# Latent attention: value products in two parts, values in equal pieces, projections as three passes on split operands

### What does this kernel compute?

```python
def mla_mix(c_q, c_kv, k_r, q_norm_w, w_uq, kv_norm_w, w_ukv, cos, sin):
    q = (rms_norm(c_q, q_norm_w) @ w_uq).reshape(B, L, MLA_HEADS, dq)
    q = jnp.concatenate([q[..., :128], apply_rope(q[..., 128:], cos, sin)], axis=-1)
    kv = (rms_norm(c_kv, kv_norm_w) @ w_ukv).reshape(B, L, MLA_HEADS, 256)
    k_nope, v = kv[..., :128], kv[..., 128:]
    k = jnp.concatenate([k_nope, broadcast(apply_rope(k_r, cos, sin))], axis=-1)
    s = jnp.einsum('bqhd,bkhd->bhqk', q, k) * scale
    p = jax.nn.softmax(s, axis=-1)
    return jnp.einsum('bhqk,bkhd->bqhd', p, v)

for l in range(DEPTH):                      # 2 layers
    u = rms_norm(h, norm_w[l]) @ w_in[l]    # c_q, c_kv, k_r and the other branches
    ...
    h = h + mix @ w_out[l]
```

### What was edited?

- `head_jobs`: a value product of the first two chunks of a head is done in two steps, key tiles 0 to 4 and then 5 to 8, in the same bank; the job kn(n + 1, 2) goes from step 7 to step 6.
- The values' nine key tiles are made in pieces of 3, 3 and 3 instead of 4, 4 and 1.
- kn, qn and qr are three fp32r passes on split latents and split weights. GpSimd makes the splits: the latents' and the first head's weights in the Fourier stage, the other heads' weights in `latent_heads`.
- The high parts lie in the memory of h. In the second layer h is stored to HBM during the input products; in both layers it is loaded again after the last projection.

```diff
 def head_jobs(s):
     n, i = divmod(s, NH)
     jobs = {0: [("kn", n + 1, 0), ("kn", n + 1, 1)], 1: [("pv", n - 1, 2)], 2: [("v", n, 0), ("v", n, 1)],
-            3: [("v", n, 2), ("qr", n, 2)], 4: [("qn", n, 2), ("pv", n, 0)], 5: [("qr", n + 1, 0)],
-            6: [("qn", n + 1, 0)], 7: [("kn", n + 1, 2), ("pv", n, 1)], 8: [("qr", n + 1, 1), ("qn", n + 1, 1)]}
+            3: [("v", n, 2), ("qr", n, 2)], 4: [("qn", n, 2), ("pv_begin", n, 0)], 5: [("pv", n, 0), ("qr", n + 1, 0)],
+            6: [("qn", n + 1, 0), ("kn", n + 1, 2)], 7: [("pv_begin", n, 1)],
+            8: [("pv", n, 1), ("qr", n + 1, 1), ("qn", n + 1, 1)]}
...
-    order = [job for s in steps for job in head_jobs(s)]
+    order = [job for s in steps for job in head_jobs(s) if job[0] != "pv_begin"]
     number = {job: j for j, job in enumerate(order)}
+    number.update({("pv_begin", n, c): number["pv", n, c] for n in range(MLA_HEADS) for c in range(2)})
...
+        @block.gpsimd
+        def _(pool):
+            for n in range(1, MLA_HEADS):
+                if n >= 2:
+                    pool.wait_ge(wqk_in[n], 16)
+                for i, (w, hi, lo) in enumerate(zip(split.w_raw(n), split.w_hi(n), split.w_lo(n))):
+                    nc.gpsimd.tensor_copy(hi, w).then_inc(wqk_hi, 1)
+                    pool.wait_ge(wqk_hi, 2 * n + i - 1)
+                    nc.gpsimd.tensor_tensor(lo, w, hi.bitcast(F32), ALU.subtract).then_inc(wqk_split, 1)
...
+            sp.wait_ge(job_done, number["qn", MLA_HEADS - 1, 2] + 1)
+            for k in range(KT):
+                sp.dma_start(split.h[:, k, :], h_source(k)).then_inc(h_back, 16)
...
                 j = number[job]
-                if j >= 2:
+                begun = kind == "pv" and c < 2
+                if j >= 2 and not begun:
                     pe.wait_ge(job_saved, j - 1)
-                if kind == "kn" and c == 0 and n >= 2:
-                    pe.wait_ge(wqk_in[n], 16)
-                if kind == "pv":
+                if kind == "kn" and c == 0 and n >= 1:
+                    pe.wait_ge(wqk_split, 2 * n)
+                if kind in ("pv_begin", "pv"):
                     pe.wait_ge(turned_saved, NH * n + 3 * c + 3)
                     pe.wait_ge(job_saved, number["v", n, 2] + 1)
-                    for t in range(NH):
+                    for t in range(5 if begun else 0, 5 if kind == "pv_begin" else NH):
...
-                    for t in range(4 * c, min(4 * c + 4, NH)):
+                    for t in range(3 * c, 3 * c + 3):
...
-                    k0, src, kt = (3, CKV, 2) if kind == "kn" else (0, CQ, 3)
-                    cols = slice(128, 256) if kind == "qr" else slice(0, 128)
-                    for k in range(kt):
-                        last = nc.tensor.matmul(bank(j), wqk[n % 2][:, k0 + k, cols], slots[:, src + k, chunk(c)],
-                                                start=(k == 0), stop=(k == kt - 1))
-                last.then_inc(job_done, 1)
+                    last = split.product(bank(j), kind, n, chunk(c))
+                if kind != "pv_begin":
+                    last.then_inc(job_done, 1)
...
+            dve.wait_ge(h_back, 16 * KT)
```

More of the change, by code:

```diff
@@ L482, in input_products @@
     with core.phase(*x.SEMAPHORES, "squared", "totalled", "csums_done", "cvar_ready", "cr_ready", "c_normed",
-                    "next_in", "row_step", "counts_in0", "counts_in1") as (block, *sems):
-        squared, totalled, csums_done, cvar_ready, cr_ready, c_normed, next_in, row_step = sems[len(x.SEMAPHORES):-2]
+                    "next_in", "row_step", "h_spilled", "counts_in0", "counts_in1") as (block, *sems):
+        (squared, totalled, csums_done, cvar_ready, cr_ready, c_normed, next_in, row_step,
+         h_spilled) = sems[len(x.SEMAPHORES):-2]
         rows = InputRows(core, core.nc.vector, slots, more, row_step, sems[-2:])
@@ L497, in _ @@
             sp.dma_start(rows.counts[0], io["inv_count"][:, 0, :]).then_inc(rows.counts_in[0], 16)
-            x.sync(sp, x.n, 1)
+            for n in range(1, x.n):
+                x.sync(sp, n + 1, n)
+                if follows and n <= KT:
+                    sp.dma_start(io["h_spill"][n - 1], h[:, n - 1, :]).then_inc(h_spilled, 16)
             sp.wait_ge(next_in, 16 * len(coming))
+            if follows:
+                sp.wait_ge(h_spilled, 16 * KT)
         @block.gpsimd
@@ L1154, in rows_of, with first_block @@
     return lambda k: tensor[:, k, :]
-def first_block(core, io, h, ident, ones):
+def first_block(core, io, h, h_split, ident, ones):
     nc = core.nc
@@ L1165, in first_block @@
         with core.scope():
+            with core.scope():
+                kept_split = core.sb("kept_split", [P, F_GATE - CKV + MLA_HEADS, TP], FR)
+                wqk_split = [core.sb(f"wqk_split{b}", [P, 5, 256], FR) for b in range(2)]
             kept = core.sb("kept_slots", [P, F_GATE - CKV + MLA_HEADS, TP])
@@ L1183, in first_block @@
                 tensors = HeadTensors(core)
-                heads = partial(latent_heads, core, io, layer, slots, mix, r, wqk, ident, tensors)
+                split = LatentSplits(core, h, slots, wqk, h_split, kept_split, wqk_split)
+                h_source = (lambda k: io["h_spill"][k]) if layer else (lambda k: io["h0"][:, k, :])
+                heads = partial(latent_heads, core, io, layer, slots, mix, r, wqk, ident, tensors, split, h_source)
             with core.scope():
                 core.sb("early_slots", [P, CKV + A_GATE - F_GATE, TP])
-                fourier_and_pool(core, io, layer, slots, mix, r, vecs, tensors)
+                fourier_and_pool(core, io, layer, slots, mix, r, vecs, tensors, split)
         mix_life.close()
@@ L1197, in first_block, with __init__, raw, hi @@
     return vecs, r[:], comes_first
-def fourier_and_pool(core, io, layer, slots, mix, rope, vecs, tensors):
+class LatentSplits:
+    Q, KV = 0, 3
+    def __init__(self, core, h, slots, wqk, h_split, kept_split, wqk_split):
+        self.nc, self.h, self.slots, self.wqk = core.nc, h, slots, wqk
+        self.h_split, self.kept_split, self.wqk_split = h_split, kept_split, wqk_split
+    def raw(self, i):
+        return self.slots[:, CQ + i if i < self.KV else CKV + i - self.KV, :]
+    def hi(self, i):
+        return self.h_split[:, i, :]
+    def lo(self, i):
+        if i == self.KV:
+            return self.h_split[:, KT - 1, :]
+        return self.kept_split[:, (CQ + i if i < self.KV else KR) - CKV, :]
+    def w_raw(self, n):
+        return self.wqk[n % 2][:, 0:3, :], self.wqk[n % 2][:, 3:5, 0:128]
+    def w_hi(self, n):
+        hi = self.h_split[:, 5 + n % 2, 0:1024]
+        return (hi[:, 0:768].rearrange("p (k n) -> p k n", k=3), hi[:, 768:1024].rearrange("p (k n) -> p k n", k=2))
+    def w_lo(self, n):
+        return self.wqk_split[n % 2][:, 0:3, :], self.wqk_split[n % 2][:, 3:5, 0:128]
+    def product(self, acc, kind, n, chunk):
+        kv = kind == "kn"
+        cols = slice(128, 256) if kind == "qr" else slice(0, 128)
+        hi, lo = self.w_hi(n)[kv], self.w_lo(n)[kv]
+        first, kt = (self.KV, 2) if kv else (self.Q, 3)
+        for k in range(kt):
+            x_hi, x_lo = self.hi(first + k)[:, chunk], self.lo(first + k)[:, chunk]
+            for part, (w, x) in enumerate(((hi, x_hi), (hi, x_lo), (lo, x_hi))):
+                last = self.nc.tensor.matmul(acc, w[:, k, cols], x, start=(k == 0 and part == 0),
+                                             stop=(k == kt - 1 and part == 2))
+        return last
+def fourier_and_pool(core, io, layer, slots, mix, rope, vecs, tensors, split):
     nc = core.nc
@@ L1218, in fourier_and_pool @@
                     "pool_done", "pool_saved", "head_done", "rope_parts", "rope_in", "kr_ready",
-                    "kr_hi_done") as (block, *sems):
+                    "kr_hi_done", "kr_split", "latent_hi", "latent_lo") as (block, *sems):
         z_done, z_saved = sems[0:2]
@@ L1222, in fourier_and_pool @@
         (time_done, even_saved, spectrum_ready, pool_done, pool_saved, head_done, rope_parts,
-         rope_in, kr_ready, kr_hi_done) = sems[2 + NQ:]
+         rope_in, kr_ready, kr_hi_done, kr_split, latent_hi, latent_lo) = sems[2 + NQ:]
+        @block.gpsimd
[11 more added lines that the diff above has]
+                    .then_inc(latent_lo, 1)
+            pool.wait_ge(latent_lo, 7)
         @block.sync
@@ L1304, in _ @@
             dve.wait_ge(kr_hi_done, 2)
-            nc.vector.tensor_tensor(kr_lo[0:64], kr, kr_hi[0:64].bitcast(F32), ALU.subtract)
+            nc.vector.tensor_tensor(kr_lo[0:64], kr, kr_hi[0:64].bitcast(F32), ALU.subtract).then_inc(kr_split, 1)
             nc.vector.tensor_tensor(kr_lo[64:P], kr_hi[64:P].bitcast(F32), kr_hi[64:P].bitcast(F32), ALU.subtract)
@@ L1411, in __init__, with latent_heads @@
         self.kr_hi, self.kr_lo = core.sb("kr_hi", [P, TP], FR, 32), core.sb("kr_lo", [P, TP], FR, 32)
-def latent_heads(core, io, layer, slots, mix, rope, wqk, ident, tensors, first_tile):
```

(27 more changed lines are left out.)

### What did one profiled run look like?

One profiled execution on the slowest core, in us unless ns is written; L12 is line 12 of the kernel. 1 busy time (PEld: TensorE's weight loads), 2 busy tenths in 40 slices (PEclk: granted clock), 3 DMA queues, 4 the chain that ended last, 5 costly groups with the idle time before them and its releaser, 6 DMA issues. The chain is left out here.

```text
span 3169.2 us, 44449 instructions
## 1 busy us (share of the span) xinstructions
PE 2997.3 (95%) x18182; PEld 2558.4 (81%) x18182; DVE 2117.7 (67%) x2634; ACT 1067.5 (34%) x1555; POOL 961.7 (30%) x656
## 2 busy tenths in 40 slices
PE   7999998999999989998999898898999999999997
PEld 7997888999878888887876776666777886888875
DVE  5535765444366645998927756777957767877798
ACT  2012333201133423322012322666315453344534
POOL 2320000333100012553322532111333443454575
PEclk9999999999999999999999999999999999999998
DMA  4111000111100002433333004222533543555543
GB/s 143 45 36 43 23 1 7 62 61 47 55 9 23 1 21 67 149 117 114 103 129 125 8 35 117 75 67 71 208 131 97 189 158 119 163 166 173 163 149 120
DMA packets 114818, 284.38 MB, mean 90 GB/s; under 512 B 15238, under 2 KB 20998, under 8 KB 114600
## 3 DMA queue, kind: packets, MB, share of 16 engines
q1 hardware_dynamic: 111304, 276.83, 26.9%
q10 hardware_dynamic: 3312, 4.72, 0.4%
HBM read 239.47 MB, written 41.44 MB: 89 GB/s over the span
## 5 line engine op out<-in xcount | busy, mean ns | idle before, releaser
L4088 PE MATMUL psum<-x,w_hi 128*128 128x512 f32 x2016 | 626.9, 392 | 8.3 <-DVE x L4059 3.1
L199 POOL CAST w_hi<-w_raw 128x1024 fp32r<-128x1024 f32 x98 | 110.0, 1122 | 1554.6 <-PE psum L212 953.7
L4088 PEld LDWEIGHTS psum<-x,w_hi 128*128 128x128 f32 x2016 | 379.1, 189 | 93.0 <-issue 7.0
L4088 PE MATMUL psum<-x,w_lo 128*128 128x512 f32 x1008 | 393.5, 390 | 0.0
L3973 POOL TENSOR_TENSOR w_lo<-w_sum,w_hi 128x512 fp32r<-128x512 f32 x180 | 251.2, 1403 | 331.2 <-ACT w_hi L3967 331.2
L1061 PE MATMUL psum<-h,w_hi 128*128 128x512 f32 x1024 | 332.4, 406 | 20.2 <-PEq L126 8.5
L203 POOL TENSOR_TENSOR w_lo<-w_raw,w_hi 128x1024 fp32r<-128x1024 f32 x98 | 260.5, 2658 | 14.8 <-DVE y L1876 7.1
L1061 PEld LDWEIGHTS psum<-h,w_hi 128*128 128x128 f32 x1024 | 191.1, 193 | 70.4 <-issue 21.6
L4088 PEld LDWEIGHTS psum<-x,w_lo 128*128 128x128 f32 x1008 | 190.0, 188 | 39.9
L212 PE MATMUL psum<-hn_hi,w_hi 128*128 128x348 f32 x864 | 188.9, 327 | 18.0 <-DVE hn_lo L409 16.5
L1061 PE MATMUL psum<-h,w_lo 128*128 128x512 f32 x512 | 203.6, 398 | 0.0
(11 more groups left out here) (503 smaller groups left out, 6495.7 us busy)
## 6 DMA issues: line engine op xcount, KB each, us to landing
w_raw<-in_w_mlp SPq DMA_DIRECT2D x169, 256.0 KB, 2.9
norm_factor<-in_w_mlp SPq DMA_DIRECT2D x87, 256.0 KB, 2.8
w_raw<-in_w_mlp SPq DMA_DIRECT2D x42, 512.0 KB, 3.6
w_raw<-in_w_in SPq DMA_DIRECT2D x36, 512.0 KB, 3.6
w_raw<-in_w_gates SPq DMA_DIRECT2D x32, 512.0 KB, 4.0
gates_kept<-gate_stage SPq DMA_DIRECT2D x64, 256.0 KB, 2.2
gates<-gates_kept SPq DMA_DIRECT2D x32, 512.0 KB, 3.3
w_raw<-in_w_out SPq DMA_DIRECT2D x24, 512.0 KB, 3.7
```

Of the source, the lines that this page charges most:

```text
L199: self.core.nc.gpsimd.tensor_copy(self.hi[:, g % 2], self.raw[:, g % 2]).then_inc(self.hi_done, 1)
L4088: last = self.core.nc.tensor.matmul(out, one[:, k, :], other[:, k, :], start=(group == 0 and k == 0 and part == 0), stop=(group == second ...
```

### How fast was the old version?

| | us |
|---|---|
| median of three runs | 3171.22 |
| the profiled execution: its own time | 3170.96 |
| the profiled execution: its span | 3169.2 |
| TensorE matmuls busy in the span | 2997.3 (95%) |
| VectorE busy | 2117.7 (67%) |
| ScalarE busy | 1067.5 (34%) |
| GpSimd busy | 961.7 (30%) |
| fp32 products of the projections (L1511), busy, 384 records, 2 for each product | 121.2 |

### What was expected?

TensorE was taken to bound the attention stage: 3171 - 20 (passes) - 7 (last head filled) + 2 (splits, traffic of h) + 20 (standstills in step 8) = 3166 us, between 3140 and 3190.

### Faster or slower?

The changed kernel takes 3234.07 us (median of 4 runs, 3230.59 to 3243.54) against 3170.61 for the kernel before: a ratio of 1.02, 95% interval 1.0181 to 1.022. It was forecast at 3166 us, between 3140 and 3190.

A forecast was written before the change was run, and what follows sets the result against it.

The forecast's parts named there:

- TensorE sets the pace: Attention stage: TensorE is busy for 58.84 of 60 us in a middle stretch, so its time per head decides.
- Three passes save 20 us: Projections kn, qn, qr: three fp32r passes take 0.484 us against 0.587 per fp32 product; 192 products save 20 us.
- Filling the last head gives 7 us back: Last head, tiles 5 and 8: halved value products fill jobless tiles, returning 3 to 4 us of idling, 7 in both layers.
- qn waits 3.3 us for the bank in step 8: Tile 8, three heads a layer: TensorE stands still 3.3 us until VectorE evicts the value product; 20 us in all.
- Splits and traffic of h cost 2 us: GpSimd's splits and the DMA storing and reloading of h run beside other work; 2 us allowed for them.
- The clock only as a rival: Attention stage: lost granted clock, 2 us a standstill, counted only in the slower outcome, not in the 3166 us sum.
- the slower case: Standstills cost clock, 2 us each; GpSimd splits hold VectorE up, 5 a layer; savings half arrive: about 3195 us; slower 0.20.

### Why was the prediction wrong?

The prediction took TensorE's work per head as what decides, found 20 us saved by the passes and 7 by filling the last head, set 20 us of standstills in step 8 against them, and came to 3166 us. The kernel took 3234.07.

The step that failed is the one on the new order of the jobs. It booked the cut value product as 7 us gained and allowed for one new wait, that for the bank in step 8; the wait that a later end of the product puts on ScalarE had no term in the sum.

The main cause of the loss, worth some 52 us, is the late copy: a value product that is cut in two ends one step later, behind the next tile's scores, and until it ends, ScalarE may not copy the next turned probabilities into the same buffer. Before, the whole product stood ahead of that tile's turning and was over when the copy was due. The wait stands in ScalarE's code (for every third tile, `job_done` of the value product before it), and the prediction does not mention it. In the changed kernel ScalarE is held so 8 times a layer, 41.3 us in the first; VectorE's low part and the maximum of the next scores stand behind that copy, the exponential behind the maximum, and TensorE's next scores behind the exponential.

Three runs show it. With the value products whole again, and all else of the change kept, the kernel took 3155.81 us. With the halves kept and the late bank of step 8 avoided, by moving the job qn from step 8 to step 1, it took 3213.83. With qn moved so and each product done whole, but in the later step, it took 3246.87: the late end costs, not the cut. Of the 58 us between the first two some 6 are qn in its new place (in the first layer the distance behind step 1 is 8.81, 8.81 and 8.99 us instead of 8.04, 8.05 and 7.57, together 2.95 us); the rest, some 52 us, is the price of the late copy, with the clock that it costs. The late bank, which the prediction did name, makes the rest of the loss: with it, the kernel takes 20 us more (3234.07 against 3213.83).

The distances between the starts of the exponentials, second head of the first layer, show where it sits (worked out from the starts in the traces, us):

| kernel | tile 4 to 5 | 5 to 6 | 7 to 8 | 8 to 0 |
|---|---|---|---|---|
| before | 8.05 | 6.07 | 8.74 | 6.77 |
| changed | 10.34 | 7.52 | 10.15 | 11.40 |
| changed, value products whole | 8.02 | 6.30 | 8.02 | 6.13 |
| changed, qn moved from step 8 to step 1 | 10.32 | 6.83 | 10.25 | 6.12 |
| as that, products whole in steps 5 and 8 | 12.00 | 6.10 | 11.99 | 6.11 |
| value products whole, kn in front of step 8 | 8.02 | 6.36 | 7.79 | 11.76 |

The late copy makes 4 to 5 and 7 to 8 longer by 2.3 and 2.2 us (qn moved, against products whole); the late bank makes 8 to 0 longer by over 5 (changed against qn moved, and kn in front of step 8 against products whole).

Point by point:

- *TensorE sets the pace.* It did so before, and does with whole products: its matmuls are busy for 93 to 94% of the time between the exponentials in both, but for 85% in the changed kernel. There the chain from a turned tile over ScalarE and VectorE to the next scores sets the pace in two steps of nine (4 to 5 and 7 to 8), and the bank behind step 8. A busy share of 98% says which engine was the limit under the old order; a new order makes new waits, and each has to be looked up in the code of every engine.
- *Three passes save 20 us.* Right in kind and nearly in size: nine passes of qr start 0.16 us apart, 1.44 us, where three fp32 products took 1.76. With whole products the kernel is 17.8 us faster than the kernel before (ratio 0.9942, 0.9921 to 0.9962), of which 7.3 and 5.8 us lie between the first and last exponential of the two layers. This run holds the equal value pieces and the moved kn too, so the passes alone were not priced. The Trainium skill, in "FP8 and Floating Point Precision", section "TensorE Precision Notes", says that true fp32 makes four passes through the array; the trace comes near it, with 0.587 us for an fp32 product and 0.161 for an fp32r pass, 3.6 times as much.
- *Filling the last head gives 7 us back.* This did not come: the last distance between exponentials was 10.20 us before and 11.86 after, 8.64 with whole products (8.65, 11.85 and 8.67 in the second layer). The halves that were to fill the short steps are what ended late.
- *qn waits 3.3 us for the bank in step 8.* The wait is real and was named, but it took 5.3 us, since the late copy had held VectorE up by then. Where the products were whole and only the bank was made late, by moving the job kn to the front of step 8, the standstill was 3.13 us, so the working was right for the case without the late copy. The price of that kernel was 37.1 us all the same (3192.92 against 3155.81), not 20: kn's passes in step 8 and the clock behind the standstill come on top.
- *Splits and traffic of h cost 2 us.* Nothing of them is seen: the first exponential starts at 285.93 us against 285.83, the way from the last exponential of the first layer to the first of the second takes 364.46 us against 364.34, and the order and the halves alone, without splits or traffic, took 3247.83 us, 74.3 above the kernel before. A cost of 2 us would be too small to be told from the spread.
- *The clock only as a rival.* Between the exponentials of the first layer, the changed kernel takes 41.8 us longer than the one with whole products. TensorE stands still for 26.4 us of that (277.14 - 236.33 against 235.36 - 220.92), and 15.4 us is the same work done more slowly (236.33 against 220.92 us busy for 1506 records, clock 0.93 against 0.99). In the second layer it is 25.4 and 13.0 of 38.4 us. So about a third of the difference is clock. The sum had no term for it; the slower case did, with 2 us a standstill, 5 a layer and half of the savings lost, which adds up to some 3200 us (3166 + 12 + 10 + 13.5), not the 3195 given, and still falls short of 3234.

Whether the two late things do more or less together than one by one is not settled. By the medians, 58.0 us for the copy and 37.1 for the bank make 95 (89 without the price of the moved qn) against 78.3 together (3234.07 - 3155.81), but each median is known to some 6 to 8 us. By the stretches between the exponentials, 55.6 and 33.2 us make 82.8 without the moved qn, against 80.2. What was left untried is the halves with a second buffer for the turned probabilities, which should lift the hold-up and keep the cut.

### What carries over to other kernels?

When work is moved to a later step, ask who waits for its end, and not only what it needs: here a buffer was read some 5 us longer, and the engine that wanted to write it held up two others, in program order. A job that gives its bank to a later job of the same step should come out of the bank early in the evicting engine's order, or the two should be a step apart. Price a standstill of TensorE with the clock that follows, and look at the granted clock of the stretch, not at that of the span.

### What did the runs show of the hardware?

TensorE's granted clock was lower where the stretch held many short standstills, with TensorE still busy for 85% of it: 0.93 and 0.94 in the changed kernel, against 0.99 and 1.00 for the same 1506 records with the value products whole. In step 5 of the second head TensorE waited 1.14 us and 1.51 us with nine short transposes between, after dense passes at a granted clock of 1.00, and the fifteen passes of the next scores ran at 0.50, the lower of its two levels (1.2 against 2.4 GHz): groups of three passes 0.87 us apart instead of 0.47. The Trainium skill, in "TensorE: Matmul & The Clock Gate", section "What's actually happening", says that the clock has these two states and that how busy the array has been lately decides between them. The trace shows both states, and agrees with the second in the mean of the stretches, but not in a way that foretells a single standstill.

But the same standstill did not always cost the clock, not even within one execution. In the next head of the changed kernel the same two waits were followed by the same fifteen passes at 1.00:

```profile
464.71 1.08 PE L1602 MATMUL psum<-ident,prob 116*116 116x116 f32 x9 [1.14 <-DVE pT_lo L1715]
467.30 0.71 PE L1567 MATMUL psum<-kn_hi,qn_hi 128*116 128x348 f32 x3 [1.51 <-ACT prob L1625]
```

The distance from tile 5 to 6 was 6.10 us there and 7.52 in the head before, so this fall cost 1.4 us. Of the six such pairs of waits (step 5, first three heads of either layer) three were followed by passes at 0.50 to 0.58, and three by passes at 1.00. With the value products whole and only the bank made late, the standstill of 3.13 us in step 8 was followed by the lower level in three of six cases, which made the distance 1.3 to 2.7 us longer (11.76 to 13.18 us against 10.48). The standstills of 5.3 us of the changed kernel were followed by it in all six. What decides between the cases is not shown here.
